# Activation sums of the seven-product scheme in pieces of 512 columns, and ScalarE's queue of one pair in another order

## The chip, the cores and the metric

One core of a Trainium2 chip runs the whole program. The metric is the device time in microseconds of one execution; the figure quoted is the median of several runs. The engines named here are TensorE (PE in the profile; PEld is its weight load), VectorE (DVE), ScalarE (ACT), GpSimd (POOL) and SyncE (SP), each with its own queue that it works off in order. They wait for one another with semaphores.

## The reference

Two transformer-like blocks of two layers each work on 1024 tokens of width 1024. The first block mixes convolution, windowed attention and gated linear attention; the second mixes a gating unit, pooling and retention, and then runs a gated feed-forward with a causal convolution of width three. Only this feed-forward of the second block is touched:

```
up   = h @ w_up                      # 1024 x 5632, 22 gate tiles and 22 value tiles of 128
conv = conv_b + sum_j padded(up)[j:] * conv_w[j]       # three taps, causal
gate, val = split(conv)
x    = x + (silu(gate) * val) @ w_down
```

## The kernel before

Activations are kept transposed, 128 channels on the partitions and tokens along the free axis. A float32 matmul is made of three passes on rounded values: w_hi with h_hi, w_hi with h_lo, w_lo with h_hi, where hi is the rounded value and lo the rest. GpSimd makes w_hi (a cast, L2936 and L3079) and w_lo (a subtraction in pieces of 256 columns, L2939 and L3081). ScalarE makes the hi parts of activations, VectorE the lo parts.

The up projection goes in pairs f = 0 to 21, each a gate tile and a value tile. Pairs 0 and 1 are made by plain projections: four tiles in two passes over the tokens (project, L827 to L829, and project_as_ready, L784 to L786). Pairs 2 to 21 (F0 = 2) use a seven-product scheme: the two tiles, the two halves of the 1024-long contraction, and the two halves of the tokens form 2 by 2 blocks that are multiplied with seven products P1 to P7 instead of eight. Each product is twelve matmuls of 128x128 with 128x512 (products, L1379 to L1381) into banks 3, 4 and 6. The scheme wants sums and differences of the four activation quarters first1, first2, second1, second2 (each 128x2048, four contraction tiles by 512 tokens). VectorE makes them once per layer with less (L2768), in place: t1, t3, t2 and t4. Then it makes the weight sums of pair 2 (weight_sums, L2755 to L2757), and t_lo of t1 and t2 (L2777), once ScalarE has rounded them (L2120). The splits of t4 and t3 come later (L2867, L2869, with ScalarE's L2132 and L2136). P6 of pair 2 waits for two splits and P7 for four.

Results in the banks are taken in two ways. ScalarE copies P1 from bank 3 to bank 4 (take_first), P6 out of bank 4 (take_u), P7 out of bank 6 (take_p7), P2 out of bank 3 (take_c11) and P3 out of bank 4 (take_c12), all at L2084. VectorE takes P5 and P4 (take_c22 at L2854, take_c21 at L2860). TensorE's order within a pair is P1, P2, P6, P7, P5, P4, P3 for pair 2 and P1, P7, P6, P2, P5, P4, P3 for the later ones. A later pair's P1 and P7 wait for the pair before; P6 and P2 wait for take_first, P5 for take_u, P4 for take_p7 and P3 for take_c22.

Meanwhile the pair before is convolved in two token halves. ScalarE writes the first tap (first_tap, L2064), VectorE adds the other two (L2806, L2808), ScalarE applies silu (gate_silu, L2070), VectorE multiplies (L2816), ScalarE rounds g (round_g, L2079) and VectorE makes the low part (L2823). VectorE's queue for a pair is the whole convolution of the pair before (whole), the weight sums of the next pair, take_c22, the last sum (L2764), take_c21. TensorE's order is pair 2, pair 3, all eight tiles of the first down product (L1419 to L1421), pair 4, and so on. GpSimd makes weight blocks in the same order, at most three ahead: the block of a product waits until the product three before it is done.

ScalarE's queue is written out by hand as far as pair 2, ending with take_c12(F0), gate_silu(1, 1), round_g(1, 1); a loop over f from F0 + 1 on follows. In the listing `less` is the helper of one line, and the loop is this one:

```
for f in range(F0 + 1, NF):
    first_tap(f - 1, 0, 0); first_tap(f - 1, 1, 0); gate_silu(f - 1, 0)
    first_tap(f - 1, 0, 1); round_g(f - 1, 0)
    take_first(f)
    gate_silu(f - 1, 1); first_tap(f - 1, 1, 1)
    take_u(f); round_g(f - 1, 1)
    take_p7(f); take_c11(f); take_c12(f)
```

Of the kernel before, what the change touches and what calls it, by code (L numbers as in the profile page):

```python
# [16 lines left out]
F32 = mybir.dt.float32  # L17
# [32 lines left out]
NF = 22  # L50
F0 = 2
# [157 lines left out]
def two_mixers(nc, xT, cT, w_mod, w_in1, w_out1, vec1, vec2, vec3, sinks, gla_up,  # L209
# [5 lines left out]
    def put(name, floats, dt=F32, where=None):  # L215
        offset = at[0] if where is None else where
        place[name] = offset
        if where is None:
            at[0] += (floats + -floats % 8) * 4
        assert offset + floats * 4 <= 229368, name  # L220
        return nc.alloc_sbuf_tensor_at(name, [P, floats], dt, offset=offset)
# [47 lines left out]
    def k(name):  # L269
        c, n = CONST_AT[name]  # L270
        if name in ("dec", "qdec", "kdec"):
            c -= NC1
            return cst2[:, c:c + n]
        return cst[:, c:c + n]
# [4 lines left out]
    def square_buffer(n, p, d):  # L279


        acc, sq, _, _ = norm_buffers(n, p)
        if d == 0:
            return acc
        at_ = (d - 1) % 3
        return wk1[:, cv_a_at + (at_ - 1) * W1:cv_a_at + at_ * W1] if (n, p) == (0, 1) and at_ else sq
# [9 lines left out]
    a = Area(wk1, 0, n1)  # L296
    xold1 = [a.take(T) for _ in range(2)]

    a = Area(wk1, 0, n1)
# [13 lines left out]
    a = Area(wk1, 0, n1)  # L313
# [4 lines left out]
    a = Area(nt, 0, 3840)  # L318
# [6 lines left out]
    a = Area(wk1, 0, n1)  # L325
# [22 lines left out]
    a = Area(wk2, 0, n2)  # L348
    xold2 = [a.take(S) for _ in range(2)]
    a = Area(wk2, 0, n2)  # L350
# [10 lines left out]
    a = Area(wk2, 0, 4 * S)  # L361
    re_cs, re_q, re_k = a.take(2 * S), a.take(S), a.take(S)
    a = Area(wk2, over, over + 8 * S)
# [12 lines left out]
    t_hi = [put(f"t_hi{i}", 2048, F32R, where=work2 + 16384 * i) for i in range(3)]  # L376
    t_lo = [put(f"t_lo{i}", 2048, F32R, where=work2 + 16384 * i + 8192) for i in range(3)]
# [6 lines left out]
    a = Area(nt, 0, 3840)  # L384
# [88 lines left out]
    sem = {n: nc.alloc_semaphore(n) for n in names}  # L473
# [137 lines left out]
    with block:  # L611
# [830 lines left out]
        def _(act):  # L1442
# [96 lines left out]
            for l in layers:  # L1539
# [77 lines left out]
                for b, w in zip(CONV_BANKS, (512, 512, 256)):  # L1617
                    o = CONV_BANKS.index(b) * 512
                    last = A(at_v[:, o:o + w], psum[b][:, 0:w], ACT.Copy)
# [8 lines left out]
                for ci, (t0, w) in enumerate(chunks):  # L1628
                    last = A(cv_rs[:, t0:t0 + w], psum[CONV_BANKS[ci]][:, 0:w], ACT.Ln, bias=EPS)
# [213 lines left out]
            for l in layers:  # L1843
# [81 lines left out]
                for j in range(2):  # L1925
                    act.wait_ge(sem["po_sum"], 2 * l + j + 1)
                    for ci in range(2):
                        last = A(x2[:, 2 + j, ci * 512:(ci + 1) * 512], psum[3 + 2 * j + ci][:, :], ACT.Copy, scale=w2("bs", j))
# [68 lines left out]
                for j in range(4):  # L1997
# [5 lines left out]
                    for b in range(2):  # L2003
                        last = A(re_v[:, b * 512:(b + 1) * 512], psum[3 + b][:, :], ACT.Copy)
# [46 lines left out]
                def first_tap(f, m, h):  # L2051


                    n = 2 * (NF * l + f) + h
                    if n:
                        act.wait_ge(sem["g_ready" if m else "ff_prod"], n)
                    u = N_UP * l + f - F0
                    if f >= F0 and m:
                        act.wait_ge(sem["taken_dve"], 2 * u + (1 if h else 2))
                    elif f >= F0:  # L2060
                        act.wait_ge(sem["taken_act"], 5 * u + (5 if h else 4))
                    wi = 22 * m + f
                    o = 2 + 512 * h
                    A((ff_v if m else gate_bank), ff_up(f, m)[:, o:o + 512], ACT.Identity, scale=w2("conv_w", 88 + wi), bias=w2("conv_b", wi))\  # L2064
                        .then_inc(sem["ff_tap"], 1)

                def gate_silu(f, h):

                    act.wait_ge(sem["ff_conv"], 2 * (NF * l + f) + h + 1)
                    A(gate_bank, gate_bank, ACT.Silu).then_inc(sem["ff_gated"], 1)  # L2070

                def round_g(f, h):

                    act.wait_ge(sem["ff_prod"], 2 * (NF * l + f) + h + 1)
                    if f == NF - 1:
                        act.wait_ge(sem["result_ready"], N_RESULT * l + U_RESULT[TAIL])
                    elif f >= 3:
                        act.wait_ge(sem["result_ready"], N_RESULT * l + U_RESULT[LAST_UNIT[(f - 3) // 2] + 1])
                    A(g_part(f, 0, h), ff_v, ACT.Copy).then_inc(sem["ff_hi"], 1)  # L2079
# [6 lines left out]
                def take_first(f):  # L2086

                    u = N_UP * l + f - F0
                    if u:
                        act.wait_ge(sem["taken_dve"], 2 * u - 1)  # L2090
                        act.wait_ge(sem["taken_act"], 5 * u)
                    take(f, "P1", 3, psum[4])

                def take_u(f):

                    u = N_UP * l + f - F0
                    if u:
                        act.wait_ge(sem["taken_dve"], 2 * u)
                    take(f, "P6", 4, ff_u)

                def take_p7(f):

                    if f > F0:
                        act.wait_ge(sem["ff_prod"], 2 * (NF * l + f))
                    take(f, "P7", 6, ff_up(f, 1)[:, 514:1026])

                def take_c11(f):

                    take(f, "P2", 3, ff_up(f, 0)[:, 2:514])

                def take_c12(f):

                    take(f, "P3", 4, ff_up(f, 0)[:, 514:1026])
# [30 lines left out]
                take_c12(F0)  # L2144
                gate_silu(1, 1)
                round_g(1, 1)
                for f in range(F0 + 1, NF):
                    first_tap(f - 1, 0, 0)
                    first_tap(f - 1, 1, 0)
                    gate_silu(f - 1, 0)  # L2150
                    first_tap(f - 1, 0, 1)
                    round_g(f - 1, 0)
                    take_first(f)
                    gate_silu(f - 1, 1)
                    first_tap(f - 1, 1, 1)
                    take_u(f)
                    round_g(f - 1, 1)
                    take_p7(f)
                    take_c11(f)
                    take_c12(f)  # L2160
# [24 lines left out]
        def _(dve):  # L2185
            V = nc.vector
            steps = [0]

            def link(ins):

                steps[0] += 1
                ins.then_inc(sem["dve_step"], 1)
                dve.wait_ge(sem["dve_step"], steps[0])
# [96 lines left out]
            for l in layers:  # L2290
# [46 lines left out]
                for j in range(2):  # L2337
                    for ci, (t0, w) in enumerate(chunks):
                        last = V.tensor_tensor(cv_a[j][:, t0:t0 + w], cv_a[j][:, t0:t0 + w], psum[CONV_BANKS[ci]][:, 0:w], ALU.subtract)
# [86 lines left out]
                for p in range(NTT // 2):  # L2426
                    dve.wait_ge(sem["zabs_ready"], 6 * l + p + 1)
                    last = V.tensor_scalar(gl_la[:, p * 512:(p + 1) * 512], psum[3 + p][:, :], 0.0, None, ALU.min)
# [141 lines left out]
            for l in layers:  # L2570
# [10 lines left out]
                for b in po_x + po_s:  # L2581
                    last = V.memset(b[:, 0:16], 0.0)
# [20 lines left out]
                for t in range(NBLK):  # L2603
                    last = V.tensor_scalar(sg_vt[:, t, :], psum[3 + t // 2][:, (t % 2) * 256:(t % 2 + 1) * 256], sg_col[:, t:t + 1], None, ALU.mult)
# [4 lines left out]
                for j in range(2):  # L2609
                    dve.wait_ge(sem["sg_sum"], 2 * l + j + 1)  # L2610
                    for hf in range(2):
                        xs = x2[:, j, hf * 512:(hf + 1) * 512].rearrange("p (n t) -> p n t", t=P)
                        last = V.scalar_tensor_tensor(xs, psum[3 + 2 * j + hf][:, :].rearrange("p (n t) -> p n t", t=P), w2("vn", j),
                                                      sg_bs[:, j * P:(j + 1) * P].unsqueeze(1).broadcast_to([P, 4, P]), ALU.mult, ALU.add)
# [57 lines left out]
                for j in range(4):  # L2672
                    r = 4 * l + j
                    dve.wait_ge(sem["re_kt"], r + 1)
                    for b in range(2):
                        last = V.tensor_tensor(re_kd[:, b * 512:(b + 1) * 512].rearrange("p (t d) -> p t d", d=P),
                                               psum[5 + b][:, :].rearrange("p (t d) -> p t d", d=P),
                                               k("kdec")[:, j * P:(j + 1) * P].unsqueeze(1).broadcast_to([P, 4, P]), ALU.mult)
# [7 lines left out]
                    for hf in range(2):  # L2686
# [4 lines left out]
                        for g in range(2):  # L2691
                            h = 2 * j + g
                            last = V.tensor_tensor(re_a[:, g * 512:(g + 1) * 512].rearrange("p (n t) -> p n t", t=P),
                                                   psum[3 + g][:, :].rearrange("p (n t) -> p n t", t=P),
                                                   k("dec")[:, h * P:(h + 1) * P].unsqueeze(1).broadcast_to([P, 4, P]), ALU.mult)
# [69 lines left out]
                    dve.sem_inc(sem["sums_ready"], 1)  # L2765

                end_q = FIRST_CHUNK[INDEX["up", l, SKEWF - 1, 1] + 1]
                less = lambda to, a, b: link(V.scalar_tensor_tensor(to, a, 1.0, b, ALU.mult, ALU.subtract))  # L2768
                less(t1_raw, second1, first1)
                less(t3_raw, second2, second1)  # L2770
                less(t2_raw, second2, t1_raw)
# [2 lines left out]
                weight_sums(F0)  # L2774
                for i, raw_t in enumerate((t1_raw, t2_raw)):
                    dve.wait_ge(sem["t_hi_ready"], 4 * l + i + 1)
                    V.tensor_tensor(t_lo[i][:, :], raw_t, t_hi[i][:, :].bitcast(F32), ALU.subtract).then_inc(sem["t_split"], 1)  # L2777

                def take_down(n, c, final=None):

# [385 lines left out]
```

## Time and profile before

| | |
|---|---|
| median of 3 runs | 3554.87 us (3551.2 to 3555.83) |
| the profiled execution | 3556.01 us, its span 3554.2 us |
| PE busy | 3395.0 us (96%) |
| DVE busy | 2138.8 us (60%) |
| ACT busy | 1097.0 us (31%) |
| POOL busy | 2020.2 us (57%) |
| granted TensorE clock, mean | 0.983 of full speed |

The feed-forward of layer one begins near 1700 us of the span, that of layer two near 2820 us. The stretch of the change, from the activation sums to the first down product, lies at 1726 to 1812 us, and again at 2846 to 2932 us. A row of a timeline has the start, the duration, engine and line, the operation, the tile it writes and the tiles it reads, shapes and count; in brackets stands the idle time of the engine before it and what ended it.

### The profile page before, as it was taken

What the parts mean: (1) busy time and instruction counts of PE and PEld (TensorE: products, weight loads), DVE (VectorE), ACT (ScalarE), POOL (GpSimd) and SP (SyncE); (2) the same over time, 40 slices, a digit from 0 to 9 for tenths busy, and PEclk for the clock granted to TensorE, in tenths of its full rate; (3) what the DMA queues carried; (4) which work ended last, traced back from release to release, by engine and by line L of the source; (5) the groups of instructions that cost most, each with busy time, mean ns of one, the idle gap of its engine ahead of it and who ended that gap; (6) DMA issues with size and microseconds to landing.
All of it is one profiled execution on the core that took longest, in us unless ns stands there. A gap on an engine that the chain in (4) does not pass through costs nothing.

```text
span 3554.2 us, 52243 instructions
## 1 busy us (share of the span) xinstructions
PE 3395.0 (96%) x19872; PEld 2721.4 (77%) x19872; DVE 2138.8 (60%) x3077; ACT 1097.0 (31%) x1803; POOL 2020.2 (57%) x2230
## 2 busy tenths in 40 slices
PE   5999999999999999999899999998999979999997
PEld 3887788878778767887678888876787768888885
DVE  5684834559672466335676666664544576666666
ACT  4114633221453332233322222233223232222222
POOL 3342013667203478448867767766646876677774
PEclk9999999999999999999999999999999989999998
DMA  5510011331001243223211111113312311111112
GB/s 216 219 54 13 2 32 38 118 119 54 19 4 42 76 166 99 60 63 125 80 54 54 54 54 54 54 66 107 95 54 84 131 43 59 54 54 54 54 36 77
DMA packets 96777, 256.63 MB, mean 72 GB/s; under 512 B 8592, under 2 KB 34192, under 8 KB 95760
## 3 DMA queue, kind: packets, MB, share of 16 engines
q1 hardware_dynamic: 80048, 215.53, 17.7%
q10 hardware_dynamic: 16480, 37.76, 3.6%
q8 instruction: 159, 2.61, 0.3%
q14 instruction: 90, 0.74, 0.1%
HBM read 228.09 MB, written 16.78 MB: 69 GB/s over the span
## 4 chain that ended last, share of the span: by engine, by line
PE 82%; DVE 8%; POOL 5%; ACT 2%; issue 2%; DMA 1%; SPq 0%; DVEq 0%; ACTq 0%; POOLq 0%
PE banks L827 11%; PE banks L829 11%; PE banks L828 11%; PE banks L1381 7%; PE banks L1380 7%; PE banks L1379 7%; PE banks L1419 4%; PE banks L1421 4%; PE banks L1420 4%; POOL w_lo L2939 4%; PE banks L962 2%; PE banks L976 2%; PE banks L995 2%; DVE nt L2231 1%; POOL w_hi L2936 1%
## 5 line engine op out<-in xcount | busy, mean ns | idle before, releaser
L827 PE MATMUL banks<-h_hi,w_hi 128*128 128x512 f32 (+1 forms) x2160 | 841.4, 390 | 27.6 <-POOLq L2944 26.4
L829 PE MATMUL banks<-h_hi,w_lo 128*128 128x512 f32 (+1 forms) x2160 | 820.9, 380 | 0.0
L828 PE MATMUL banks<-h_lo,w_hi 128*128 128x512 f32 (+1 forms) x2160 | 817.4, 378 | 0.0
L2936 POOL CAST w_hi<-raw 128x1024 fp32r<-128x1024 f32 x198 | 231.8, 1171 | 983.1 <-PE banks L829 555.9
L2939 POOL TENSOR_TENSOR w_lo<-raw,w_hi 128x256 fp32r<-128x256 f32 x792 | 752.6, 981 | 15.9
L827 PEld LDWEIGHTS banks<-h_hi,w_hi 128*128 128x128 f32 x2160 | 408.6, 189 | 124.8 <-POOLq L2944 38.0
L828 PEld LDWEIGHTS banks<-h_lo,w_hi 128*128 128x128 f32 x2160 | 408.7, 189 | 84.5 <-issue 7.7
L829 PEld LDWEIGHTS banks<-h_hi,w_lo 128*128 128x128 f32 x2160 | 407.9, 189 | 78.3
L1419 PE MATMUL banks<-g_slot,w_hi 128*128 128x512 f32 x704 | 281.0, 399 | 10.4 <-DVE g_slot L2823 7.3
L1421 PE MATMUL banks<-g_slot,w_lo 128*128 128x512 f32 x704 | 278.7, 396 | 0.0
L1420 PE MATMUL banks<-g_slot,w_hi 128*128 128x512 f32 x704 | 277.6, 394 | 0.0
L2786 DVE TENSOR_TENSOR x<-banks,x 128x512 f32<-128x512 f32 x352 | 242.7, 689 | 30.7 <-PE banks L1421 5.9
L1379 PE MATMUL banks<-h_hi,w_hi 128*128 128x512 f32 x640 | 249.5, 390 | 3.3 <-ACT banks L2084 1.4
L1381 PE MATMUL banks<-h_hi,w_lo 128*128 128x512 f32 x640 | 251.9, 394 | 0.0
L1380 PE MATMUL banks<-h_lo,w_hi 128*128 128x512 f32 x640 | 251.1, 392 | 0.0
L2084 ACT ACTIVATE nt<-banks 128x512 f32<-128x512 f32 x160 | 95.5, 598 | 479.4 <-PE banks L1381 479.3
L2326 DVE SCALAR_TENSOR_TENSOR wk<-wk,v 128x1024 f32<-128x1024 f32 (+1 forms) x180 | 218.6, 1241 | 4.3
L3081 POOL TENSOR_TENSOR w_lo<-s,w_hi 128x256 fp32r<-128x256 f32 x240 | 209.9, 895 | 9.6
L1379 PE MATMUL banks<-t_hi,w_hi 128*128 128x512 f32 x480 | 189.1, 394 | 21.9 <-ACT banks L2084 21.5
L1381 PE MATMUL banks<-t_hi,w_lo 128*128 128x512 f32 x480 | 191.1, 398 | 0.0
L1380 PE MATMUL banks<-t_lo,w_hi 128*128 128x512 f32 x480 | 190.3, 396 | 0.0
L1471 ACT ACTIVATE nt<-x 128x512 f32<-128x512 f32 (+1 forms) x124 | 80.7, 652 | 341.2 <-DVE nt L2220 275.2
(299 smaller groups left out, 5984.1 us busy)
## 6 DMA issues: line engine op xcount, KB each, us to landing
raw<-w_in SPq DMA_DIRECT2D x118, 512.0 KB, 3.3
raw<-w_out SPq DMA_DIRECT2D x64, 512.0 KB, 3.3
pair_y<-w_ffn SPq DMA_DIRECT2D x20, 1024.0 KB, 5.0
raw<-w_ffn SPq DMA_DIRECT2D x20, 1024.0 KB, 4.9
x<-w_mod SPq DMA_DIRECT2D x16, 1024.0 KB, 6.9
wk<-residual ACTq DMA_DIRECT2D x42, 256.0 KB, 2.9
piece<-w_down SPq DMA_DIRECT2D x40, 256.0 KB, 2.9
nt<-w_down SPq DMA_DIRECT2D x40, 256.0 KB, 2.8
```

Source lines behind the costliest of these rows:

```text
L827: mm(o, wh[:, ws], hi[:, kt, t0:t0 + n], start=kt == 0, stop=False)
L828: mm(o, wh[:, ws], lo[:, kt, t0:t0 + n], start=False, stop=False)
L829: last = mm(o, wl[:, ws], hi[:, kt, t0:t0 + n], start=False, stop=kt == nk - 1)
L1379: mm(psum[bank], w_hi[:, ws], hi, start=first and kt == 0, stop=False, skip_group_check=True)
L1380: mm(psum[bank], w_hi[:, ws], lo, start=False, stop=False, skip_group_check=True)
L1381: last = mm(psum[bank], w_lo[:, ws], hi, start=False, stop=kt == 3, skip_group_check=True)
L1419: mm(bank, w_hi[:, ws], g_part(f, 0, p), start=kt == 0, stop=False)
L1420: mm(bank, w_hi[:, ws], g_part(f, 1, p), start=False, stop=False)
L1421: last = mm(bank, w_lo[:, ws], g_part(f, 0, p), start=False, stop=kt == 1)
L2786: link(V.tensor_tensor(xs, psum[DOWN_BANKS[q % 4]], xs, ALU.add))
L2936: link(G.tensor_copy(w_hi[:, sl], raw[:, sl]))
L2939: last = G.tensor_tensor(w_lo[:, piece], raw[:, piece], w_hi[:, piece].bitcast(F32), ALU.subtract)
```

## The change

`less` makes its difference in four pieces of 512 columns with a plain subtraction in place of one multiply-and-subtract over 2048 columns, and waits for completion behind the last piece. It makes the four activation sums, and now the two t_lo splits as well. ScalarE's queue for pair F0 + 1 is taken out of the loop and written out: take_first stands ahead of the taps of pair F0, and take_u ahead of the first rounding.

```diff
@@ ScalarE
                 gate_silu(1, 1)
                 round_g(1, 1)
-                for f in range(F0 + 1, NF):
+                take_first(F0 + 1)
+                first_tap(F0, 0, 0)
+                first_tap(F0, 1, 0)
+                gate_silu(F0, 0)
+                first_tap(F0, 0, 1)
+                take_u(F0 + 1)
+                round_g(F0, 0)
+                gate_silu(F0, 1)
+                first_tap(F0, 1, 1)
+                round_g(F0, 1)
+                take_p7(F0 + 1)
+                take_c11(F0 + 1)
+                take_c12(F0 + 1)
+                for f in range(F0 + 2, NF):
@@ VectorE
-                less = lambda to, a, b: link(V.scalar_tensor_tensor(to, a, 1.0, b, ALU.mult, ALU.subtract))
+                def less(to, a, b):
+
+                    for o in range(0, 2048, 512):
+                        last = V.tensor_tensor(to[:, o:o + 512], a[:, o:o + 512], b[:, o:o + 512], ALU.subtract)
+                    link(last)
+
                 less(t1_raw, second1, first1)
@@
                     dve.wait_ge(sem["t_hi_ready"], 4 * l + i + 1)
-                    V.tensor_tensor(t_lo[i][:, :], raw_t, t_hi[i][:, :].bitcast(F32), ALU.subtract).then_inc(sem["t_split"], 1)
+                    less(t_lo[i][:, :], raw_t, t_hi[i][:, :].bitcast(F32))
+                    dve.sem_inc(sem["t_split"], 1)
```

## Rows read from the trace of the kernel before

**Rows 1.** The page, busy time by engine.
```profile
PE 3395.0 (96%) x19872; PEld 2721.4 (77%) x19872; DVE 2138.8 (60%) x3077; ACT 1097.0 (31%) x1803; POOL 2020.2 (57%) x2230
```
**Rows 2.** Busy time by stretch: stretch, its length, busy us of each engine.
```profile
1812.00:1900.00 88.00, 88.00 (x385) 71.94 (x384) 60.48 (x77) 21.38 (x35) 55.63 (x73) 1.00 0.18 57
```
**Rows 3.** TensorE's timeline around its gaps.
```profile
1738.14 0.79 PE L827 MATMUL banks<-h_hi,w_hi 128*128 128x512 f32 x1 [6.62 <-POOLq L2944]
...
1747.47 0.50 PE L827 MATMUL banks<-h_hi,w_hi 128*128 128x512 f32 x1 [2.17 <-POOLq L2944]
...
1787.44 0.39 PE L1381 MATMUL banks<-t_hi,w_lo 128*128 128x512 f32 x1
1796.29 0.79 PE L1379 MATMUL banks<-t_hi,w_hi 128*128 128x512 f32 x1 [8.46 <-ACT banks L2084]
...
1797.31 0.63 PE L1381 MATMUL banks<-t_hi,w_lo 128*128 128x512 f32 x1
...
1811.46 0.39 PE L1419 MATMUL banks<-g_slot,w_hi 128*128 128x512 f32 x1
```
**Rows 4.** GpSimd's timeline, the w_lo pieces of four projection blocks.
```profile
1721.14 4.51 POOL L2939 TENSOR_TENSOR w_lo<-raw,w_hi 128x256 fp32r<-128x256 f32 x4
...
1727.18 10.86 POOL L2939 TENSOR_TENSOR w_lo<-raw,w_hi 128x256 fp32r<-128x256 f32 x4
...
1739.68 7.68 POOL L2939 TENSOR_TENSOR w_lo<-raw,w_hi 128x256 fp32r<-128x256 f32 x4
...
1748.72 3.59 POOL L2939 TENSOR_TENSOR w_lo<-raw,w_hi 128x256 fp32r<-128x256 f32 x4
```
**Rows 5.** VectorE's timeline from the activation sums to take_c22 of pair 3.
```profile
1726.38 11.07 DVE L2768 SCALAR_TENSOR_TENSOR sums<-sums 128x2048 f32<-128x2048 f32 x4
...
1741.44 5.34 DVE L2777 TENSOR_TENSOR t_lo<-sums,t_hi 128x2048 fp32r<-128x2048 f32 x2
1746.70 0.74 DVE L2806 SCALAR_TENSOR_TENSOR banks<-early_up,v,banks 128x512 f32<-128x512 f32 x1
...
1753.65 0.69 DVE L2823 TENSOR_TENSOR g_slot<-nt,g_slot 128x512 fp32r<-128x512 f32 x1
1756.93 0.75 DVE L2806 SCALAR_TENSOR_TENSOR nt<-early_up,v,nt 128x512 f32<-128x512 f32 x1 [2.59 <-ACT nt L2064]
...
1758.73 0.69 DVE L2816 TENSOR_TENSOR nt<-nt,banks 128x512 f32<-128x512 f32 x1
...
1764.27 2.29 DVE L2867 TENSOR_TENSOR h_lo<-sums,h_hi 128x2048 fp32r<-128x2048 f32 x1 [0.68 <-ACT h_hi L2132]
...
1798.51 0.75 DVE L2806 SCALAR_TENSOR_TENSOR nt<-nt,v 128x512 f32<-128x512 f32 x1 [0.88 <-ACT nt L2064]
...
1806.25 0.69 DVE L2854 TENSOR_TENSOR nt<-banks,nt 128x512 f32<-128x512 f32 x1 [0.25 <-PE banks L1381]
```
**Rows 6.** VectorE's timeline in an earlier stage, low parts of the mixer's output.
```profile
1611.52 9.00 DVE L2650 TENSOR_TENSOR h_lo<-x,h_hi 128x512 fp32r<-128x512 f32 x8
```
**Rows 7.** GpSimd's timeline in that stage.
```profile
1615.47 4.50 POOL L2939 TENSOR_TENSOR w_lo<-raw,w_hi 128x256 fp32r<-128x256 f32 x4
```
**Rows 8.** ScalarE's timeline: last projection's copy, roundings, tap, bank copy.
```profile
1760.37 0.60 ACT L1840 ACTIVATE early_up<-banks 128x512 f32<-128x512 f32 x1 [3.47 <-PE banks L829]
1761.09 0.63 ACT L2079 ACTIVATE g_slot<-nt 128x512 fp32r<-128x512 f32 x1
...
1787.89 0.63 ACT L2079 ACTIVATE g_slot<-nt 128x512 fp32r<-128x512 f32 x1 [3.40 <-DVEq L2817]
...
1794.42 0.78 ACT L2064 ACTIVATE banks<-nt,v 128x512 f32<-128x512 f32 x1 [2.60 <-DVEq L2817]
...
1795.66 0.57 ACT L2084 ACTIVATE banks<-banks 128x512 f32<-128x512 f32 x1
...
1801.23 0.62 ACT L2079 ACTIVATE g_slot<-nt 128x512 fp32r<-128x512 f32 x1
```
**Rows 9.** TensorE's timeline in layer two, the same place.
```profile
2916.04 0.79 PE L1379 MATMUL banks<-t_hi,w_hi 128*128 128x512 f32 x1 [8.46 <-ACT banks L2084]
```

## The prediction

> **What bounds the kernel now.** I read the page's busy shares first: TensorE is busy 96% of the span [rows 1], so only its gaps can be won or lost. Then the busy time by stretch: from 1812 us on, behind the stage that the diff touches, TensorE is busy in every microsecond while VectorE is busy 60.48 of 88 [rows 2]. So whatever moves the start of that stretch moves the end of the kernel by as much. The measure is the first matmul of the down products at 1811.46 [rows 3], twice, since layer two repeats the pattern, down to the gap of 8.46 us [rows 9].
>
> Next the order in time of each engine ahead of 1811.46. TensorE has three gaps of note: 6.62 and 2.17 us, where it waits for the low parts of the weights from GpSimd, and 8.46 us, where it waits for a ScalarE copy out of a bank [rows 3]. GpSimd's four w_lo pieces of one block take 4.51 us in the stage before, 10.86 us while VectorE makes the four 2048-column sums, and 7.68 us while VectorE makes t_lo [rows 4, 5]. 10.86 is four times 2.7, and one long sum is 2.7: one GpSimd piece gets through per VectorE instruction.
>
> Are the first two gaps on the path? VectorE runs without idle from 1726.38 through sums, weight sums and t_lo to 1746.70, then does the convolution of pair 0 until the product at 1758.73, which ends at 1759.42 [rows 5]. In it there is one wait, 2.59 us, that TensorE's late projections cause; the same wait is 0.88 in the next pair [rows 5], so some 1.7 of it is owed to TensorE. Then ScalarE evacuates the last projection at 1760.37, rounds g at 1761.09 [rows 8], and the split of t4 starts on VectorE at 1764.27 [rows 5]. From there the chain alternates between VectorE and ScalarE until round_g of pair 1 at 1787.89 and the P1 copy of pair 3 at 1795.66 [rows 8]. So the path is VectorE's queue; TensorE's late projections hold it by some 1.7 us only, however long the gaps are.
>
> **The change part by part.**
>
> *Sums in pieces.* Four instructions become sixteen of 512 columns with two SBUF inputs. What one costs with GpSimd at work is shown by another line of the same form: eight low parts of 128x512, one behind the other, in 9.00 us, 1.125 each, while GpSimd made w_lo pieces at 4.50 for four, also 1.125 each [rows 6, 7]. That is strict turn and turn about. With nobody in the way such an instruction takes 0.69, and per 512 columns a long one takes 0.57 (2.29 for 2048) [rows 5]. GpSimd has three whole blocks to make in this stretch and no reason to pause, so I take 1.125: 16 x 1.125 = 18.0, with 0.2 for the four waits on completion 18.2, against 11.07 [rows 5]. That is 7.1 later. Bounds: 16 x 0.69 = 11.0 (no loss) and 16 x 1.23 = 19.7, where 1.23 is what an instruction would take that meets a whole GpSimd turn besides its own 0.69 (0.69 + 1.125 - 0.57 = 1.24). The other instruction type (subtract alone for multiply and subtract) I price at nothing: inside GpSimd's turn it hides.
>
> The Trainium skill, "SBUF — State Buffer", on the engine side's shared port pair, says that an instruction of VectorE with two SBUF inputs and one of GpSimd exclude each other for the whole length of the one that started. Read so, one turn would be a whole piece of each: 0.57 and 0.9, the latter from four w_lo pieces in 3.59 us at 1748.72, where VectorE mostly works on banks [rows 4]. The estimate by the rule is 1.4 to 1.5 a piece, 23 us for the sums, nearly 5 more per layer, 3570 in all. The rows with 1.125 for both engines speak for a shorter hold, and the sum goes by them.
>
> *The t_lo splits in pieces.* Eight pieces for two instructions of 5.34 together [rows 5]. They now start at 1748.5. GpSimd has by then finished the projection blocks and P1 and P2, and makes P6's block as soon as TensorE is done with the last projection (1749.5, below); behind that it has nothing until P1's result. So about three pieces at 1.125 and five at 0.6: 6.4, with the waits 6.6, that is 1.3 more. Bounds: 8 x 0.6 = 4.8 and 8 x 1.23 = 9.8. VectorE enters the convolution 8.4 late, at 1755.1.
>
> *What TensorE wins.* The w_lo pieces come in 4.5 instead of 10.86 and 7.68, so the projections start 6.4 and then another 3.2 us earlier; with the slow stretch behind each gap gone, the last ends near 1749.5, over 10 us earlier. On the path this is worth the 1.7 above and, with GpSimd idle, some 0.3 of contention in the convolution: its product ends at 1759.42 + 8.4 - 2.0 = 1765.8. The rounding of g, held until 1761.09 by the last projection, follows at once at 1765.9: 4.8 late, and so is the split of t4 (1769.1) and all of the chain behind it, where every step is the same as before and waits for the step before it. P1 of the first pair waits for the last projection's copy, which stands in ScalarE's queue behind taps that are now late: P1 starts near 1764.4, ends before 1769.7, and P2 waits for the copy behind t4 in any case.
>
> *ScalarE's order in pair 3.* take_first goes from 1795.66 to right behind the rounding at 1787.89 + 0.63 [rows 8]; P6 could start at 1789.2 instead of 1796.29. That is 7.1 early. But the products behind it wait too (times without the 4.8). P6 and P2 take 12 matmuls each at 0.2286 (385 in 88.00 us further on [rows 2]), 2.75, and end at 1794.7. P5 waits for take_u, now behind the tap of 1794.42, itself 0.3 late because take_first stands ahead of the two taps: copy at 1795.5, P5 from 1796.2. P4 waits for take_p7, which stays behind the last rounding; that was at 1801.23 [rows 8] and moves hardly at all, since VectorE's convolution sets it: P4 from 1802.5. P3 waits for take_c22 on VectorE, which ended at 1806.25 + 0.69 [rows 5] and stands behind that same convolution and the weight sums; with GpSimd ahead it ends between 1806.0 and 1806.9. So P3 runs from 1806.3 or so and ends at 1809.1; P4 comes behind a gap of 3.5, and behind a gap the matmuls can be slow: after the one of 8.46 they are listed at 0.63 instead of 0.39, and the sixty up to 1811.46 took 15.17 us [rows 3] where 0.2286 each makes 13.7, so up to 1.5 may be lost: 1809.8. I take 1809.4: 2.1 earlier than 1811.46, of the 7.1. Bounds: nothing, and 4.
>
> **Sum.** +4.8 - 2.1 = +2.7 in a layer, +5.4 in both. The profiled execution took 3556.01 (span 3554.2), so 3561.4; the median of the timed runs, 3554.87, is 1.1 lower: 3560.3, forecast 3560.
>
> **The rivals.**
> *A, the pieces cost VectorE nothing.* If GpSimd uses only the cracks between pieces, sixteen at 0.69 are as long as four at 2.7. For it: GpSimd's turn would be served during the 0.12 of fixed cost in each. Against it: the rows with 1.125. Then 1.7 falls away instead: (-1.7 - 2.1) x 2 = -7.6: 3547.
> *B, the order is worth more.* If VectorE's convolution of pair 2 and the last two copies aren't late (for instance since GpSimd now works elsewhere in time), P3 ends 4 to 5 us earlier: (+4.8 - 4.5) x 2 = +0.6, and with cheaper pieces (1.0 each, -2.0 a layer) -3.4: about 3552. Against it: take_c22 at 1806.25 follows VectorE's work without a gap over 0.25.
> *C, the VectorE chain pays in full (the slower side).* Every piece meets GpSimd at 1.23, also the eight of t_lo: +8.6 and +4.5, less 3.6 saved (2.0 in the convolution and 1.6 at the rounding), 9.5; and the slow matmuls leave 1.5 of the order's gain. (9.5 - 1.5) x 2 = +16: 3571. It decides from about 1.2 per piece. For it: whenever VectorE pauses for a completion, GpSimd can take a whole turn. Against it: those that stand next to each other start every 1.125.
> *D, nothing moves*, because both parts are off the path: 3555. Against it: VectorE's queue has no idle time to absorb seven more microseconds.
>
> **Chances.** Forecast (3556 to 3565 its own range) 0.48, A 0.14, B 0.14, C 0.19, D 0.05. What this kernel's measurement can tell from no change is about 0.2%, 7 us: faster means under 3547.8, slower over 3562. Faster: half of A and a little of B, 0.11. Slower: C and a third of the forecast's case, 0.35. Same: 0.54. The range goes from A's edge to C: 3548 to 3571.
>
> **What would show it.** In the profile after, the four w_lo pieces beside the sums should take about 4.5 instead of 10.86, and the gaps of 6.62 and 2.17 be gone; the sixteen pieces should span 18 us (11 would be A, 20 C); the split of t4 should start about 43 us behind the start of the sums instead of 37.9; P6 of pair 3 should start about 1 us behind the rounding, with new short gaps ahead of P5, P4 and P3, and P3 should end 45.1 behind the start of the t4 split instead of 47.2. I am wrong if the chain from the t4 split on was bound by GpSimd's blocks, which would move with the earlier projections, or if the pieces run without turns.

## The result: 3562.91 us, 0.24% slower

The changed kernel took 3562.91 us (median of nine runs, 3558.16 to 3568.26), the one before 3554.87 (nine runs, 3549.8 to 3556.24); the ratio is 1.0024 with a 95% interval of 1.0014 to 1.0034. In a second set of runs the ratio was 1.0028 (1.0017 to 1.0040). The forecast was 3560, range 3548 to 3571.

The profiled execution took 3558.16 us, only 2 more than the profiled one before, so its whole length says little. The stages ahead of the change differ from profile to profile by some microseconds (the activation sums began at 1726.38 us before [rows 5] and at 1723.29 after). I use a length within the stage, called S below: it goes from the start of the activation sums to the first matmul of the down products. Before it was 1811.46 - 1726.38 = 85.1 us in layer one [rows 3, 5], after it is 90.0; in layer two it went from 86.6 to 89.1.

VectorE's timeline after, where the answers to [rows 5] stand (start, duration, instruction; idle time before it in brackets):

```profile
1723.29 18.49 DVE L2784 TENSOR_TENSOR sums<-sums 128x512 f32<-128x512 f32 x16
...
1745.24 7.63 DVE L2784 TENSOR_TENSOR t_lo<-sums,t_hi 128x512 fp32r<-128x512 f32 x8
1753.02 0.75 DVE L2825 SCALAR_TENSOR_TENSOR banks<-early_up,v,banks 128x512 f32<-128x512 f32 x1
...
1761.15 0.75 DVE L2825 SCALAR_TENSOR_TENSOR nt<-early_up,v,nt 128x512 f32<-128x512 f32 x1 [0.88 <-ACT nt L2064]
...
1766.67 2.29 DVE L2886 TENSOR_TENSOR h_lo<-sums,h_hi 128x2048 fp32r<-128x2048 f32 x1 [1.21 <-ACT h_hi L2132]
...
1807.20 0.69 DVE L2873 TENSOR_TENSOR nt<-banks,nt 128x512 f32<-128x512 f32 x1 [0.22 <-DVE s L2770]
```

The sums take 18.49 instead of 11.07, the two splits 7.63 instead of 5.34. The wait of 2.59 in the convolution is down to 0.88. The split of t4 (the row of h_lo with 2048 columns, L2886) starts 43.4 behind the start of the sums instead of 37.9.

GpSimd after, against [rows 4]. Its w_lo pieces no longer starve (4.50 for four instead of 10.86), and later it stands idle for 16 us:

```profile
1724.09 4.50 POOL L2958 TENSOR_TENSOR w_lo<-raw,w_hi 128x256 fp32r<-128x256 f32 x4
...
1730.72 4.49 POOL L2958 TENSOR_TENSOR w_lo<-raw,w_hi 128x256 fp32r<-128x256 f32 x4
...
1748.08 0.78 POOL L3098 CAST w_hi<-s 128x512 fp32r<-128x512 f32 x1 [0.23 <-POOL w_lo L3100]
1748.94 2.18 POOL L3100 TENSOR_TENSOR w_lo<-s,w_hi 128x256 fp32r<-128x256 f32 x2
1767.16 2.27 POOL L3098 CAST w_hi<-pair_y 128x512 fp32r<-128x512 f32 x1 [16.04 <-PE banks L1381]
```

TensorE after, against [rows 3]. The two early gaps of 6.62 and 2.17 are gone but for short ones (0.85 the longest), and TensorE now waits 14.78 us in one piece ahead of the first product. The gap of 8.46 has become three:

```profile
1761.90 0.77 PE L1379 MATMUL banks<-h_hi,w_hi 128*128 128x512 f32 x1 [14.78 <-ACTq L1841]
...
1791.45 0.50 PE L1379 MATMUL banks<-t_hi,w_hi 128*128 128x512 f32 x1 [1.23 <-ACT banks L2084]
...
1798.21 0.50 PE L1379 MATMUL banks<-t_hi,w_hi 128*128 128x512 f32 x1 [0.98 <-ACT nt L2084]
...
1804.86 0.80 PE L1379 MATMUL banks<-h_hi,w_hi 128*128 128x512 f32 x1 [3.62 <-ACT nt L2084]
...
1810.15 0.63 PE L1379 MATMUL banks<-h_hi,w_hi 128*128 128x512 f32 x1
...
1813.27 0.40 PE L1419 MATMUL banks<-g_slot,w_hi 128*128 128x512 f32 x1
```

ScalarE after, against [rows 8]: the P1 copy right behind the rounding, the P6 copy behind the tap, and the P7 copy (the first of the last two) behind the last rounding.

```profile
1790.29 0.63 ACT L2079 ACTIVATE g_slot<-nt 128x512 fp32r<-128x512 f32 x1 [3.40 <-DVEq L2836]
1790.82 0.58 ACT L2084 ACTIVATE banks<-banks 128x512 f32<-128x512 f32 x1
...
1796.86 0.78 ACT L2064 ACTIVATE banks<-nt,v 128x512 f32<-128x512 f32 x1 [2.51 <-DVEq L2836]
1797.58 0.58 ACT L2084 ACTIVATE nt<-banks 128x512 f32<-128x512 f32 x1
...
1803.69 0.63 ACT L2079 ACTIVATE g_slot<-nt 128x512 fp32r<-128x512 f32 x1 [2.61 <-DVEq L2836]
1804.23 1.07 ACT L2084 ACTIVATE nt<-banks 128x512 f32<-128x512 f32 x2
```

In the stretch behind the change nothing is won or lost: TensorE is again busy in all of it, as in [rows 2]. The row has the length, then busy us of TensorE, its weight load, VectorE, ScalarE and GpSimd, and behind them the granted TensorE clock.

```profile
1812.00:1900.00 88.00, 88.00 (x385) 71.89 (x384) 59.49 (x76) 20.87 (x34) 54.71 (x72) 1.00 0.17 58
```

### The profile page after: what moved, and what is told of

Read it like the earlier page. It is cut to its first block, busy times and chain, and to the rows that moved or that the text cites. A ratio compares the mean times of both kernels' runs of the same rounds, so it can differ in the third digit from the quotient of the medians.

```text
span 3556.2 us, 52283 instructions
## 1 busy us (share of the span) xinstructions
PE 3394.0 (95%) x19872; PEld 2718.2 (76%) x19872; DVE 2154.0 (61%) x3113; ACT 1095.9 (31%) x1803; POOL 2004.6 (56%) x2230
## 3 DMA queue, kind: packets, MB, share of 16 engines
q8 instruction: 158, 2.59, 0.3%
## 4 chain that ended last, share of the span: by engine, by line
PE 80%; DVE 11%; POOL 3%; ACT 3%; issue 2%; DMA 1%; SPq 0%; DVEq 0%; ACTq 0%; POOLq 0%
PE banks L827 11%; PE banks L829 10%; PE banks L828 10%; PE banks L1381 7%; PE banks L1380 7%; PE banks L1379 6%; PE banks L1419 4%; PE banks L1421 4%; PE banks L1420 4%; PE banks L962 2%; POOL w_lo L2958 2%; PE banks L976 2%; PE banks L995 2%; DVE nt L2244 1%; DVE h_lo L2260 1%
## 5 line engine op out<-in xcount | busy, mean ns | idle before, releaser
L2958 POOL TENSOR_TENSOR w_lo<-raw,w_hi 128x256 fp32r<-128x256 f32 x792 | 734.8, 957 | 15.9
```

The lines of the kernel that those rows point to most:

```text
L2958: last = G.tensor_tensor(w_lo[:, piece], raw[:, piece], w_hi[:, piece].bitcast(F32), ALU.subtract)
```

## The experiments

**One part alone: pieces_only and order_only.** The first has the new `less` and its use for t_lo in the kernel before; the second has only the new queue of ScalarE. Expected:

> Sums and t_lo splits in pieces of 512, ScalarE's queue as before. Measure S: from the start of the activation sums to the first matmul of the down products, 85.1 and 86.6 us in the two layers before, 90.0 and 89.1 with the whole change. Theory (each short VectorE instruction takes a turn with a GpSimd piece, and VectorE's queue is the path): the split of t4 starts 43.4 behind the start of the sums instead of 37.9, the gap ahead of P6 of pair 3 is 8.5 again, S is 90.6 and 92.1, the kernel some 11 us above the one before: 3566. Rival (TensorE's gaps are the path and the new order is what costs): S is 75 to 80, and the kernel is faster than the one before by 10 us or more. Second rival (the pieces are free, the time of the whole change comes from elsewhere): within 2 us of before.

> Only ScalarE's queue of pair 3 in the new order; the sums and splits stay whole. Theory: P6 of pair 3 starts about 1.2 us behind the rounding of pair 1 instead of 8.4, but P5, P4 and P3 wait for take_u, take_p7 and take_c22, so S falls by 0.5 to 3 us in a layer, according to how long the matmuls behind the gap ahead of P4 stay slow: 1 to 6 us in all, 3551. Rival (the 8.46 us gap is worth what it is long): S falls by 7 in a layer, 3541. Rival (the order costs): over 3555.

Measured: pieces_only 3567.85 us, ratio 1.0041 (1.0028 to 1.0053); order_only 3551.07, ratio 0.9994 (0.9985 to 1.0003). In the profile of pieces_only the split of t4 starts 43.4 behind the sums in both layers, S is 91.3 and 90.9, and the gap ahead of P6 is back (8.43). VectorE's and TensorE's timelines of pieces_only:

```profile
1726.43 18.49 DVE L2771 TENSOR_TENSOR sums<-sums 128x512 f32<-128x512 f32 x16
...
1769.81 2.72 DVE L2873 TENSOR_TENSOR h_lo<-sums,h_hi 128x2048 fp32r<-128x2048 f32 x1 [1.21 <-ACT h_hi L2132]
```

```profile
1802.12 0.79 PE L1379 MATMUL banks<-t_hi,w_hi 128*128 128x512 f32 x1 [8.43 <-ACT banks L2084]
...
1817.75 0.39 PE L1419 MATMUL banks<-g_slot,w_hi 128*128 128x512 f32 x1
```

In order_only the split of t4 is at 36.3 and 37.8, and from there to the first down matmul it takes 45.1 and 45.4 instead of 47.2 and 48.7 before; S is 81.4 and 83.1. TensorE's timeline of order_only shows the same three gaps as the whole change:

```profile
1790.63 0.50 PE L1379 MATMUL banks<-t_hi,w_hi 128*128 128x512 f32 x1 [1.23 <-ACT banks L2084]
...
1797.38 0.51 PE L1379 MATMUL banks<-t_hi,w_hi 128*128 128x512 f32 x1 [0.97 <-ACT nt L2084]
...
1804.03 0.79 PE L1379 MATMUL banks<-h_hi,w_hi 128*128 128x512 f32 x1 [3.61 <-ACT nt L2084]
```

So the pieces are the loss and the order a small gain. The timed runs of order_only alone don't tell that gain from nothing, but the stage does. From the split of t4 to the first down matmul, the twelve stretches with the old order (before, pieces_only and four of the runs below) took 47.2 to 48.7, in the mean 47.7. The ten with the new order (after, after_again, after_zero_tlo, order_only and order_c22) took 45.1 to 46.6, in the mean 45.5. That the early gaps of TensorE were the path is refuted: in pieces_only they are gone and the kernel is 0.41% slower.

**Is it the length or the type of the instruction? long_subtract and pieces_old_op.**

```diff
 long_subtract
-                less = lambda to, a, b: link(V.scalar_tensor_tensor(to, a, 1.0, b, ALU.mult, ALU.subtract))
+                less = lambda to, a, b: link(V.tensor_tensor(to, a, b, ALU.subtract))
 pieces_old_op, against pieces_only
-                        last = V.tensor_tensor(to[:, o:o + 512], a[:, o:o + 512], b[:, o:o + 512], ALU.subtract)
+                        last = V.scalar_tensor_tensor(to[:, o:o + 512], a[:, o:o + 512], 1.0, b[:, o:o + 512], ALU.mult, ALU.subtract)
```

> The four sums whole, 2048 columns, but with the plain subtraction instead of multiply and subtract; the rest as before. It tells the type of the instruction from its length. Theory (length alone): sums 10.6 to 11.1, w_lo beside them 10.5 to 10.9, split of t4 37.5 to 37.9 behind the start. If the type mattered, the sums would be near 9.2 (2.29 each, as the lone splits are) or near 18.

> Pieces of 512 for sums and t_lo, but with the old instruction, multiply and subtract. Theory (length alone, the rest hides in GpSimd's turn): sums 18.5 to 19, w_lo 4.5, t_lo 7.2 to 8. If the plain subtraction were what costs, the sums would be 13 or less.

VectorE's timeline of long_subtract, then of pieces_old_op:

```profile
1729.73 11.06 DVE L2768 TENSOR_TENSOR sums<-sums 128x2048 f32<-128x2048 f32 x4
```

```profile
1727.39 18.50 DVE L2771 SCALAR_TENSOR_TENSOR sums<-sums 128x512 f32<-128x512 f32 x16
1749.36 7.63 DVE L2771 SCALAR_TENSOR_TENSOR t_lo<-sums,t_hi 128x512 fp32r<-128x512 f32 x8
```

Beside GpSimd the type is worth nothing at either length: 11.06 against 11.07, and 18.50 against 18.49. Each was executed once, as were gpsimd_waits and after_zero_tlo below; one execution of the kernel before, on the same occasion, took 3558.36, long_subtract 3557.91 and pieces_old_op 3567.24. In long_subtract the split of t4 came at 38.0 in one layer and at 36.2 in the other, where I had said 37.5 to 37.9; the section on the prediction takes that up.

**What does a piece wait for? gpsimd_waits and halves.** In the first, GpSimd begins the weight block beside the sums only when they are done; in the second, pieces have 1024 columns.

```diff
 gpsimd_waits, against pieces_only
+                if SEQ[g][0] == "up" and (SEQ[g][2], SEQ[g][5]) == (1, 1):
+                    pool.wait_ge(sem["sums_ready"], N_SUM * SEQ[g][1] + 1)
 halves, against pieces_only
-                    for o in range(0, 2048, 512):
+                    for o in range(0, 2048, 1024):
```

> Pieces as in the change (ScalarE's order as before), but GpSimd begins the weight block that it makes beside the activation sums only when these are done. If the 1.15 us per piece are turns with GpSimd, the sixteen now stand 0.6 apart and take 9.8 to 10.2 us, less than the 11.07 of the four whole ones beside GpSimd; if they are a fixed cost of short instructions (start, completion, write-back), they take 18.5 again. The t_lo splits, which then meet GpSimd all the way, take 9 instead of 7.6.

> Sums and t_lo splits in pieces of 1024 instead of 512, plain subtraction, ScalarE's queue as before. Theory of turns: a piece costs its own 1.15 and half a GpSimd piece, 1.7, so the eight sums take 13.8 us against 11.07 whole and 18.5 to 18.9 in pieces of 512; GpSimd's four w_lo pieces take 6.8 against 10.86 and 4.5; t_lo 5.5 to 6.8. The split of t4 starts 39 to 40 behind the sums, the kernel is 2 to 4 us above the one before: 3558. If the cost were a fixed one per instruction (0.45 each), the sums would take 11.07 + 4 x 0.45 = 12.9; if the loss came from GpSimd going first whenever it wants, 16 or more.

VectorE's timeline of gpsimd_waits, then TensorE's. Sixteen pieces alone take 10.09, eight beside GpSimd 8.72:

```profile
1725.13 10.09 DVE L2771 TENSOR_TENSOR sums<-sums 128x512 f32<-128x512 f32 x16
...
1738.78 8.72 DVE L2771 TENSOR_TENSOR t_lo<-sums,t_hi 128x512 fp32r<-128x512 f32 x8
```

```profile
1741.59 0.80 PE L827 MATMUL banks<-h_hi,w_hi 128*128 128x512 f32 x1 [11.29 <-POOLq L2952]
...
1811.00 0.39 PE L1419 MATMUL banks<-g_slot,w_hi 128*128 128x512 f32 x1
```

VectorE's timeline of halves, and GpSimd's beside it:

```profile
1730.09 13.80 DVE L2771 TENSOR_TENSOR sums<-sums 128x1024 f32<-128x1024 f32 x8
1747.77 6.56 DVE L2771 TENSOR_TENSOR t_lo<-sums,t_hi 128x1024 fp32r<-128x1024 f32 x4
```

```profile
1730.88 6.61 POOL L2945 TENSOR_TENSOR w_lo<-raw,w_hi 128x256 fp32r<-128x256 f32 x4
```

The cost is turns with GpSimd, not a fixed one of short instructions: the same sixteen pieces take 10.09 without it and 18.49 with it. Beside GpSimd an instruction takes 1.16, 1.73 and 2.77 us at 512, 1024 and 2048 columns (18.49 / 16, 13.80 / 8, 11.07 / 4). A straight line through the three, an estimate, gives about 0.6 for each instruction and 0.55 per 512 columns. GpSimd gets about one w_lo piece in per VectorE instruction each time: its pieces take 1.13, 1.65 and 2.7. halves took 3559.29 us, ratio 1.0013 (1.0005 to 1.0022), between the two lengths; its split of t4 came at 38.4 in both layers, a little ahead of the 39 to 40 that I had said.

gpsimd_waits also shows which engine the stage hangs on. TensorE's early gap grew from 6.62 to 11.29, and yet S is 85.9 and 86.8, as in the kernel before (85.1 and 86.6) and 4 to 5 below pieces_only. With the turns beside the sums taken away, nearly all of the loss is gone. Its one execution took 3557.11.

**Is VectorE's queue alone the path? after_zero_tlo.**

```diff
 against the changed kernel
-                    less(t_lo[i][:, :], raw_t, t_hi[i][:, :].bitcast(F32))
-                    dve.sem_inc(sem["t_split"], 1)
+                    V.memset(t_lo[i][:, :].bitcast(F32), 0.0).then_inc(sem["t_split"], 1)
```

> The whole change, with the two low parts t_lo of t1 and t2 set to zero by two fills instead of made by eight subtractions, so this part of the result is left out. Theory (VectorE's queue alone is the path from the sums to the split of t4): the fills take 2 to 3 us instead of 7.6, and the split of t4 starts earlier by the same 5 or so, 38.5 behind the sums instead of 43.4, and the gap of TensorE ahead of the first product shrinks from 14.8 to 10. Rival (TensorE's projections or GpSimd's blocks set it): it stays at 43.

VectorE's timeline of after_zero_tlo:

```profile
1746.87 1.76 DVE L2795 MEMSET t_lo<- 128x2048 f32 x1 [0.60 <-ACT t_hi L2120]
1749.01 1.76 DVE L2795 MEMSET t_lo<- 128x2048 f32 x1 [0.37 <-issue]
...
1764.26 2.29 DVE L2885 TENSOR_TENSOR h_lo<-sums,h_hi 128x2048 fp32r<-128x2048 f32 x1 [1.22 <-ACT h_hi L2132]
```

The fills end 26.3 behind the start of the sums (1750.77 - 1724.46), where the eight pieces ended at 29.6 (1752.87 - 1723.29): 3.3 earlier. The split of t4 starts at 39.8 instead of 43.4, 3.6 earlier (40.2 in layer two), and TensorE's gap is 11.21 instead of 14.78. I had said 38.5, since I took the fills for shorter, 2 to 3 us; they take 3.9 with the waits between. What VectorE saves arrives in full. The rival, that it stays at 43, falls. The one execution took 3553.11.

**What sets P4 and P3? order_c22 and order_p7.** Both are order_only with take_c22 of pair 3 ahead of the weight sums of pair 4; order_p7 also swaps two entries in ScalarE's queue.

```diff
 both, VectorE
+                    if f == F0 + 1:
+                        take_c22(f)
                     if f < NF - 1:
                         weight_sums(f + 1)
-                    take_c22(f)
+                    if f > F0 + 1:
+                        take_c22(f)
 order_p7, ScalarE
-                round_g(F0, 1)
                 take_p7(F0 + 1)
+                round_g(F0, 1)
```

> The new order of ScalarE's queue, sums whole as before, and VectorE's take_c22 of pair 3 ahead of the weight sums of pair 4 instead of behind them. P3 of pair 3 waits for take_c22, which then comes 2.3 to 3.7 us earlier, ahead of P4's end. Theory (VectorE's queue sets P3): the gap ahead of P3 is gone and S is shorter by up to 1 us a layer than with the order alone: 3549 to 3551. Rival (P4 behind its slow start sets P3): no difference to the order alone. If the weight sums are needed sooner than thought, the kernel loses 3 us a layer somewhere behind pair 3.

> The new order, sums whole, take_c22 of pair 3 ahead of the weight sums, and besides take_p7 of pair 3 ahead of the last rounding of pair 2. P4 then waits one ScalarE instruction less: its gap is 3.0 to 3.1 instead of 3.6, and from the split of t4 to the first down matmul it takes 44.8 instead of 45.4, as long as the matmuls behind the gap stay slow for as long; 1 us in all, 3550, not told from the run without it. If take_c22 set P3 after all, the rounding that comes 0.5 later would show and nothing be won.

order_c22 took 3550.95 us, ratio 0.9989 (0.9980 to 0.9998). Its take_c22 starts 38.3 behind the split of t4 instead of 40.5, but from that split to the down products it needs 45.4 in both layers, as order_only with 45.1 and 45.4. So the theory falls: take_c22 is not what sets P3, P4 behind its gap is. order_p7 took 3548.62 us, ratio 0.9984 (0.9975 to 0.9993), the fastest here, with 44.9 in both layers. TensorE's timeline of order_p7:

```profile
1798.97 0.50 PE L1379 MATMUL banks<-h_hi,w_hi 128*128 128x512 f32 x1 [3.11 <-ACT nt L2084]
```

Its gap is 0.5 shorter, as expected. The intervals of order_c22 and order_p7 overlap, so the 2 us between them are not shown.

**The whole change again: after_again.**

> The whole change beside it on the same chip: 1.0024 of before as in the first runs, and 8 to 13 us above the kernel with the order alone. Its S again 89 to 90.

3561.86 us, ratio 1.0028 (1.0017 to 1.0040), 11 above the 3551.07 of the order alone, which was timed in another set of runs (the kernel before: 3553.03 here, 3553.16 there). The split of t4 is at 43.4 again, S is 88.7 and 88.9, a little under the 89 to 90 that I had said.

## Why the prediction was right

- *Which queue is the path.* Right: the pieces cost what VectorE loses, though TensorE got its weights earlier and waits 14.78 us for it (pieces_only, gpsimd_waits, after_zero_tlo).
- *1.125 per piece, 18.2 for the sums.* Measured 1.16 and 18.49, 18.91 in layer two. The turns are what costs (gpsimd_waits). The estimate by the page "SBUF — State Buffer" of the Trainium skill, section "SBUF: two separate sides", where one side blocks the other for a whole instruction, was 1.4 to 1.5 a piece and 23 in all. The trace has less, 1.16, and the measurement decides. That the wait comes once per instruction, and that GpSimd gets one in per VectorE instruction, agrees with it.
- *6.6 for the t_lo splits.* This term was mis-sized: 7.63 and 7.21. I let GpSimd fall idle after three pieces. It was still at P2's block when the splits began, then cast P6's at 1748.08, and ended at 1751.12, when 5.9 of the 7.63 were over.
- *The split of t4 4.8 late.* It is 5.5 late (43.4 against 37.9) in both layers. In layer one VectorE enters the convolution 9.4 later behind the start of the sums (29.73 against 20.32) instead of 8.4: 1.0 more for the splits, 0.3 more for the sums, and 0.3 in all saved between them. The convolution and the rounding then give back 3.9 instead of 3.6.
- *What TensorE wins is 1.7 in the wait and some contention.* Right: the wait is 0.88. I called it the one wait in the convolution; there is another of 0.91 ahead of it, the same before and after. But the 1.7 is not in every execution of a kernel with whole sums, and one profile could not show that. There are five such profiles (before, order_only, order_c22, order_p7, long_subtract) with two stages each. In five of the ten stages, among them both of the kernel before, TensorE's second gap was 1.8 to 2.2 us. The clock granted to it in the 3.9 us behind that gap was 0.56 to 0.66 of full speed, mostly its lower level of 1.2 GHz; VectorE waited 2.57 to 2.65, and the split of t4 came at 37.8 to 38.0. In the other five the gap was 0.7 to 1.6, the granted clock 1.00, the level of 2.4 GHz; the wait was 0.89, and the split came at 36.2 to 36.3. Against these the pieces cost 7.1 to 7.2. Layer one of the kernel before, then of order_only:

```profile
1747.50:1751.40 3.90, 3.90 (x10) 3.12 (x11) 3.33 (x4) 0.85 (x2) 3.72 (x4) 0.56 0.00 0
```

```profile
1750.70:1754.60 3.90, 3.90 (x17) 3.22 (x18) 3.31 (x4) 1.21 (x3) 3.75 (x4) 1.00 0.00 0
...
1758.60 0.96 DVE L2819 SCALAR_TENSOR_TENSOR nt<-early_up,v,nt 128x512 f32<-128x512 f32 x1 [0.89 <-ACT nt L2064]
```

- *2.1 from the new order.* P6 came 1.16 behind the start of the rounding, and the gaps ahead of P5 and P4 are there (0.98 and 3.62, forecast 1.5 and 3.5). The gap ahead of P3 that I had also named is not there. Of P4's slow start, up to 1.5 us, I had counted only 0.3 (1809.4 instead of 1809.1). In fact it cost 1.5 to 1.8 in nine of the ten stages with this gap, so P4 ends later, and take_c22 is done by then. From 1804.86 to 1813.27 the 24 matmuls took 8.41 us, against 5.49 at 0.2286 each, so 2.9 were lost, and the order gave 0.6 in layer one of that profile (46.6 against 47.2); in layer two 1.7 were lost, and the order gave 3.0 (45.7 against 48.7). In after_again it gave 1.9 and 3.2. The mean of the four is 2.2, and the means of all the stretches above differ by 2.1. The size was right and what P3 waits for was not, so that the number fits this closely is in part luck.
- *Sum +5.4.* In the two profiles S grew by 7.4 in all (4.9 and 2.5), in after_again by 5.9; the timed runs say 8.0. The mechanism and the sign stood, the size was low. Of the 2.0 between 5.4 and 7.4, 1.4 lie in the split of t4 (5.5 late instead of 4.8, twice), most of that in the t_lo term, and 0.6 in the order (3.6 instead of 4.2 in that profile). What the timed runs have beyond the 7.4 fits the 1.7 that was not always there to win. An estimate from all the profiles puts the split of t4 at 37.05 in the mean with whole sums and at 43.4 with pieces, and the order at 2.1: (6.35 - 2.1) x 2 = 8.5. The forecast was under my line of 0.2% and the result is just above it; the likeliest class, no change (0.54), was not met, the second (0.35) was.

The rivals: A (free pieces) falls with 18.49. D (nothing moves) falls with that and with the timed ratios of pieces_only (1.0041) and of the whole change. B (the order is worth more, 4 to 5 a layer) falls with the 2.1 of the order. C had the right side, but its 1.23 a piece was not reached by the sums, and the loss it gave, 16, was twice too large.

Open: the timed differences and those of S agree only within some 5 us (order_only: S 7.2 shorter than before in its one profile, timed 2 shorter; pieces_only: S 10.5 longer, timed 14.7). What lies outside S in the profiled spans went from 3377 to 3388 us between kernels that are the same there. Most of that lies ahead of the sums of layer one, which began at 1723.29 (after) to 1731.14 (order_c22). The length of an execution goes with the granted clock of the run: the nine of the changed kernel go from 3558.16 at a mean of 0.984 to 3568.26 at 0.980. Why the clock differs from one execution to the next stays open, and by S of one profile the kernel with the order can't be sized. Pieces in the sums alone, with the t_lo splits whole, were not run, so the share of each rests on the durations in the profiles.

## What to carry to other kernels

An instruction of one engine that starves another is no loss while the starved one has slack. Before cutting it up, find whose queue ends last: here it was the queue that did the starving, and short turns made it pay 7 us in the sums so that an engine that then waited 15 could be early. When a wait is taken away ahead of the first of several dependent copies, price the later copies too; of a gap of 8.46 only about 2 came back. And look at a stage in more than one profile before taking a wait for a fixed one: the 1.7 us here is there in half of the stages.

## What was not expected of the hardware

How long TensorE stays slow behind a gap is not set by the length of the gap. In layer one of the profile after, behind the 3.62 us ahead of P4, the matmuls were listed at 0.63 until 1810.15, at a granted clock of 0.50 (the 1.2 GHz level), and 2.9 us were lost:

```profile
1804.90:1810.50 5.60, 5.60 (x13) 4.42 (x14) 3.54 (x7) 0.39 (x1) 0.01 (x1) 0.50 0.16 47
```

In layer two, behind the same 3.62, the clock stayed at 1.00 for the first matmuls and was 0.51 from 2930.4 to 2933.5 only; the first down matmul came 7.21 behind P4's first (2929.33 to 2936.54), 1.7 lost. Of the ten stages with this gap (3.61 or 3.62), nine lost 1.5 to 1.8, and the one in layer one of after 2.9. Earlier in the stage, behind a gap of 2.17, the granted clock fell to 0.56, and behind one of 1.61 it stayed at 1.00; the stage that follows came out 1.6 apart. An execution can differ from the next by 1 to 2 us at each of these places, in each of the two layers.
